# A hybrid attention and convolution block: the first stage in another order of blocks, halo in 16 transfers, mask rows in two pieces

### Which function is being tuned?

```python
n = rms_norm(h, mix_norm_g)                       # h: 4 x (16 meta + 4096) x 1024
z = n @ w_in                                      # 1696 columns
a, gate, c_q, c_kv, k_r = split(z, [512, 1024, 1408, 1664])
u = a * sigmoid(gate)                             # "gate units" in this text
u = causal_depthwise_conv(u, conv_w, conv_b)      # 31 taps
u = silu(layer_norm(u, conv_ln_g, conv_ln_b))
q = rms_norm(c_q, q_norm_g) @ w_uq                # 8 heads of 64 + 32 rotary
k_nope, v = rms_norm(c_kv, kv_norm_g) @ w_ukv
o = block_causal_attention(q, k, v, chunk_id)     # chunks of 64 frames
h = h + concat(rms_norm(u), rms_norm(o)) @ w_out
g, val = causal_depthwise_conv(rms_norm(h) @ w_ffn_up)   # 3 taps
h = rms_norm(h + (silu(g) * val) @ w_ffn_down)
```

### What was edited?

The blocks of stage 1 come in another order: two blocks of the other half, twelve own blocks, eight of the other half, the halo, six more of the other half, the meta rows, and the last four own blocks. The gate units of the first three segments then come one to a step behind the twelve own blocks, those of the halo next, those of the last segment at the end. The other half's blocks get two small transposed tiles of their own (nTp), which lie over the last two slices of the tap tile T, so those two slices are built late. The query part of the input weights is issued at the start, the gate part in steps 4 to 15 and not 11 to 18. The halo tile has another layout, with the channels of R in another order (rg), so that 16 transfers place it and not 64. The phase transfers of segment 0 are spread between the last block loads, those of segments 1 and 2 come ahead of the halo. The 17 mask rows go in a transfer of 16 rows and one of 1 row. The tap tile is built from step 19 and not from step 22.

```diff
+    A.lo = mark1 - 2 * 36 * 32 * 2
+    nTp = [A.up("nTp%d" % i, [128, 8, 128], BF) for i in range(2)]
...
-    uTh = A.up("uTh", [128, 4, 128], BF)
+    uTh = A.up("uTh", [128, 4, 4, 4, 8], BF)
...
+    B1 = [other_block(n) for n in range(2)] + [own_block(n) for n in range(12)] + [other_block(n) for n in range(2, 10)]
+    B1.append((xh_d, 0, 128, "halo", 0, None, -1, None, 0))
+    B1 += [other_block(n) for n in range(10, 16)]
+    B1.append((meta_d, 0, NMETA, "other", 16, NPRE, None, 16, None))
+    B1 += [own_block(n) for n in range(12, 16)]
...
-    for g in range(5, 10):
-        ntok = 128 if g == 5 else 512
+    NT_SLOT = [0, 1, 2, 1]
+    for k in range(3):
         for i in range(4):
-            GL.append((g, i, g - 6, ntok, group_last[g] + 5 + i))
+            GL.append((nTs[NT_SLOT[k]], at_block["own", 4 * k + 3], i, k, 512, at_block["own", 11] + 6 + 4 * k + i))
+    for i in range(4):
+        GL.append((nTs[0], at_block["halo", 0], i, -1, 128, GL[11][5] + 1 + i))
+    for i in range(4):
+        GL.append((nTs[NT_SLOT[3]], at_block["own", 15], i, 3, 512, at_block["own", 15] + 5 + i))
+    GLU_OF_SEG = [4, 8, 12, 20]
+    GLU_OF_HALO = 16
+    NWGLU = [4, 6, 7, 9, 10, 12, 13, 15]
...
     def on_dve(b):
-        return b < 17 and b % 2 == 1
+        return b < 14 and b % 2 == 1
...
+    def sp_phases(e, s, n0, count):
+        if n0 == 0:
+            e.wait_ge(s_glu, GLU_OF_SEG[s])
+        for n in range(n0, n0 + count):
+            f, gm = n // 4, n % 4
+            e.dma_start(R[f * 32:f * 32 + 32, 4 * gm:4 * gm + 4, s, 8:136], uT[gm * 32:gm * 32 + 32, :, s, f, :]).then_inc(s_rel[s], 16)
...
-        e.wait_ge(s_glu, 4)
+            if b >= 26:
+                sp_phases(e, 0, (b - 26) * 2, 2)
+        sp_phases(e, 1, 0, 16)
+        sp_phases(e, 2, 0, 16)
+        e.wait_ge(s_glu, GLU_OF_HALO)
         for f in range(4):
             for gm in range(4):
-                for i in range(4):
-                    e.dma_start(R[f * 32:f * 32 + 32, 4 * i + gm, :, 0:8],
-                                uTh[gm * 32:gm * 32 + 32, i, f * 32:f * 32 + 32].rearrange("c (s n) -> c s n", s=4)).then_inc(s_relh, 16)
-        for s in range(4):
-            e.wait_ge(s_glu, 8 + 4 * s)
-            for f in range(4):
-                for gm in range(4):
-                    e.dma_start(R[f * 32:f * 32 + 32, gm:16:4, s, 8:136], uT[gm * 32:gm * 32 + 32, :, s, f, :]).then_inc(s_rel[s], 16)
+                e.dma_start(R[f * 32:f * 32 + 32, 4 * gm:4 * gm + 4, :, 0:8].rearrange("c g s n -> c (g s) n"),
+                            uTh[gm * 32:gm * 32 + 32, f, :, :, :].rearrange("c i s n -> c (i s) n")).then_inc(s_relh, 16)
+        sp_phases(e, 3, 0, 16)
...
         for i in range(4):
             e.dma_start(KTs[i][64:96, :], krotT[:, :]).then_inc(s_msk, 16)
-            e.dma_start(KTs[i][96:113, :], maskk_d.ap()).then_inc(s_msk, 16)
-            e.dma_start(QTs[i][96:113, :, :].rearrange("p k c -> p (k c)"), maskq_d.ap()).then_inc(s_msk, 16)
+            for (r0, r1) in ((0, 16), (16, 17)):
+                e.dma_start(KTs[i][96 + r0:96 + r1, :], maskk_d.ap()[r0:r1, :]).then_inc(s_msk, 16)
+                e.dma_start(QTs[i][96 + r0:96 + r1, :, :].rearrange("p k c -> p (k c)"), maskq_d.ap()[r0:r1, :]).then_inc(s_msk, 16)
...
     def pool_program(e):
         e.memset(mhalf[:], -0.5).then_inc(s_mhalf, 1)
         e.dma_start(win[:, :, 1408:1696], win_d.ap()[:, :, 1408:1696], max_dma_last_dim=8192).then_inc(s_wkv, 16)
+        e.dma_start(win[:, :, 1024:1408], win_d.ap()[:, :, 1024:1408], max_dma_last_dim=8192).then_inc(s_wq, 16)
...
-            if t == 10:
-                e.dma_start(win[:, :, 1024:1408], win_d.ap()[:, :, 1024:1408], max_dma_last_dim=8192).then_inc(s_wq, 16)
-            if 11 <= t < 19:
-                e.dma_start(win[:, t - 11, 0:1024], win_d.ap()[:, t - 11, 0:1024], max_dma_last_dim=8192).then_inc(s_wglu, 16)
+            if t in NWGLU:
+                kc = NWGLU.index(t)
+                e.dma_start(win[:, kc, 0:1024], win_d.ap()[:, kc, 0:1024], max_dma_last_dim=8192).then_inc(s_wglu, 16)
...
-            if t == 22:
+            if t == 19:
                 e.wait_ge(s_wtab, 16)
                 e.wait_ge(s_cpat, 16)
-            if 22 <= t < 38:
-                e.tensor_tensor(T[:, t - 22, :, :], chan_eye.unsqueeze(1).broadcast_to([128, 36, 32]),
-                                wtab[:, t - 22, :].unsqueeze(2).broadcast_to([128, 36, 32]), ALU.mult).then_inc(s_T, 1)
+            if t == 36:
+                e.wait_ge(s_plat, units_of(at_block["other", 16])[-1] + 1)
+            if 19 <= t < 33 or t in (36, 37):
+                g = t - 19 if t < 33 else t - 22
+                e.tensor_tensor(T[:, g, :, :], chan_eye.unsqueeze(1).broadcast_to([128, 36, 32]),
+                                wtab[:, g, :].unsqueeze(2).broadcast_to([128, 36, 32]), ALU.mult).then_inc(s_T, 1)
```

More of the change, by code:

```diff
@@ L139, in build, with rg @@
     R = A.up("R", [128, 16, 4, 136], BF)
+    def rg(g):
+        return g % 4 * 4 + g // 4
     mark_R = A.lo
@@ L142, in build @@
     mark1 = A.lo
+    A.lo = mark1 - 2 * 36 * 32 * 2
+    nTp = [A.up("nTp%d" % i, [128, 8, 128], BF) for i in range(2)]
+    assert A.lo <= mark1
+    A.lo = mark1
     win = A.up("win", [128, 8, 1696], BF)
@@ L225, in sem, with other_block, own_block @@
         return es.enter_context(nc.semaphore(name))
[L228 to L237, removed]
+    def other_block(n):
+        return (xp_d, n * 128, 128, "other", n, n * 128, None, n, None)
+    def own_block(n):
+        return (xw_d, n * 128, 128, "own", n, KOWN + n * 128, n * 128, 17 + n, 1 + n)
+    B1 = [other_block(n) for n in range(2)] + [own_block(n) for n in range(12)] + [other_block(n) for n in range(2, 10)]
[3 more added lines that the diff above has]
+    B1 += [own_block(n) for n in range(12, 16)]
     NB1 = len(B1)
@@ L253, in units_of, with nT_of, nT_readers @@
         return [n for n in (kv_at.get(b), q_at.get(b)) if n is not None]
-    group_last = {}
-    for b, blk in enumerate(B1):
-        group_last[blk[4]] = b
+    at_block = {(blk[3], blk[4]): b for b, blk in enumerate(B1)}
+    NT_SLOT = [0, 1, 2, 1]
     GL = []
-    for g in range(5, 10):
-        ntok = 128 if g == 5 else 512
+    for k in range(3):
         for i in range(4):
-            GL.append((g, i, g - 6, ntok, group_last[g] + 5 + i))
+            GL.append((nTs[NT_SLOT[k]], at_block["own", 4 * k + 3], i, k, 512, at_block["own", 11] + 6 + 4 * k + i))
[6 more added lines that the diff above has]
+    NWGLU = [4, 6, 7, 9, 10, 12, 13, 15]
+    def nT_of(b):
+        _, _, nb, kind, n = B1[b][:5]
+        if kind == "own":
+            return nTs[NT_SLOT[n // 4]][:, :, n % 4 * 128:n % 4 * 128 + nb]
+        if kind == "halo":
+            return nTs[0][:, :, 0:nb]
+        return nTp[n % 2][:, :, 0:nb]
+    def nT_readers(b):
+        _, _, _, kind, n = B1[b][:5]
+        if kind == "other" and n >= 2:
+            return units_of(at_block["other", n - 2])[-1] + 1, 0
+        if kind == "halo":
+            return units_of(at_block["own", 3])[-1] + 1, 4
+        if (kind, n) == ("own", 12):
+            return units_of(at_block["own", 7])[-1] + 1, 8
+        return 0, 0
     def on_dve(b):
-        return b < 17 and b % 2 == 1
+        return b < 14 and b % 2 == 1
     def n_dve(b):
@@ L269, in n_act @@
         return b - n_dve(b)
-    STEPS1 = max(NB1 + 9, GL[-1][4] + 2)
+    STEPS1 = max(NB1 + 9, GL[-1][5] + 2)
     s_ident = sem("ident_loaded")
@@ L549, in sp_program @@
         e.dma_start(ident[:], ident_d.ap()).then_inc(s_ident, 16)
-        for b, (src, row, nb, r0, g, kcol, wcol, ck, cq) in enumerate(B1):
+        for b, (src, row, nb, kind, n, kcol, wcol, ck, cq) in enumerate(B1):
             if b >= NX:
@@ L558, in sp_program @@
             if b == 3:
+                e.dma_start(gq[:], gq_d.ap()).then_inc(s_gq, 16)
+            if b == 5:
                 e.dma_start(cpat[:], cpat_d.ap()).then_inc(s_cpat, 16)
                 e.dma_start(vecs[:], vecs_d.ap()).then_inc(s_vecs, 16)
-            if b == 24:
+            if b == 16:
                 e.dma_start(ropeq[64:128, :, :].rearrange("p k c -> p (k c)"), ropeq_d.ap()).then_inc(s_ropeq, 16)
-            if b == 5:
-                e.dma_start(gq[:], gq_d.ap()).then_inc(s_gq, 16)
-        e.wait_ge(s_glu, 4)
+            if b >= 26:
[3 more added lines that the diff above has]
+        e.wait_ge(s_glu, GLU_OF_HALO)
         for f in range(4):
             for gm in range(4):
-                for i in range(4):
-                    e.dma_start(R[f * 32:f * 32 + 32, 4 * i + gm, :, 0:8],
-                                uTh[gm * 32:gm * 32 + 32, i, f * 32:f * 32 + 32].rearrange("c (s n) -> c s n", s=4)).then_inc(s_relh, 16)
-        for s in range(4):
-            e.wait_ge(s_glu, 8 + 4 * s)
-            for f in range(4):
-                for gm in range(4):
```

(62 more changed lines are left out.)

### What does the profiler show before the change?

One profiled execution on the slowest core, in us unless ns is written; L12 is line 12 of the kernel. 1 busy time (PEld: TensorE's weight loads), 2 busy tenths in 40 slices (PEclk: granted clock), 3 DMA queues, 4 the chain that ended last, 5 costly groups with the idle time before them and its releaser, 6 DMA issues.

```text
span 1202.7 us, 26693 instructions; the slowest of 8 cores (1190.2 to 1202.7 us)
## 1 busy us (share of the span) xinstructions
PE 1061.5 (88%) x9015; PEld 583.3 (49%) x9124; DVE 688.2 (57%) x1197; ACT 730.0 (61%) x1175; POOL 367.1 (31%) x468
## 2 busy tenths in 40 slices
PE   2679999935888897899998998999999999999997
PEld 2445557913445454455554444444444444444443
DVE  3777763743455542543203996888888888822222
ACT  4766652547977886888995996555555555411111
POOL 3766633520211422333201222333333333300000
PEclk9989999866999998999998999999999999999999
DMA  8982115211111112110051771333223322223332
GB/s 235 194 221 89 38 12 88 65 27 13 14 14 14 14 7 53 30 37 29 24 120 39 231 223 44 58 64 65 53 53 53 54 53 37 70 71 105 123 123 88
DMA packets 92020, 88.53 MB, mean 74 GB/s; under 512 B 66320, under 2 KB 69392, under 8 KB 91628
## 3 DMA queue, kind: packets, MB, share of 16 engines
q1 hardware_dynamic: 81168, 64.58, 19.2%
q0 software_dynamic: 10720, 22.24, 11.3%
HBM read 86.84 MB, written 16.78 MB: 86 GB/s over the span
## 4 chain that ended last, share of the span: by engine, by line
PE 55%; SPq 26%; issue 7%; DVE 6%; POOL 2%; DMA 2%; ACT 1%; DVEq 0%; POOLq 0%; ACTq 0%
PE ps L1106 25%; SPq L590 15%; PE ps L1130 13%; PE ps L1018 6%; SPq L575 4%; PE ps L1045 4%; SPq L569 3%; SPq L595 2%; PE ps L843 2%; DMA win<-win 1%; DVE h L1614 1%; DVE n L1623 1%; SPq L599 1%; SPq L582 1%; PE ps L1073 1%
## 5 line engine op out<-in xcount | busy, mean ns | idle before, releaser
L1261 ACT ACTIVATE PT<-ps 128x1024 bf16<-128x1024 f32 x320 | 296.5, 1046 | 54.2 <-PE ps L1018 52.8
L1106 PE MATMUL ps<-nT,wup 128*128 128x512 bf16 x1374 | 306.2, 380 | 4.9 <-DVE acc L1637 2.9
L1106 PEld LDWEIGHTS ps<-nT,wup 128*128 128x128 bf16 x1408 | 135.3, 97 | 166.1 <-issue 5.7
L1313 ACT ACTIVATE acc<-ps,vecs 128x512 f32<-128x512 f32 x176 | 127.1, 773 | 136.7 <-PE ps L1106 136.7
L1018 PE MATMUL ps<-QT,KT 96*128 96x512 bf16 (+6 forms) x672 | 189.3, 370 | 16.9 <-DMA QT<-maskq 13.5
L1045 PEld LDWEIGHTS ps<-Vt,PT 128*128 128x128 bf16 (+1 forms) x2496 | 111.9, 98 | 102.4 <-issue 66.9
L1045 PE MATMUL ps<-Vt,PT 128*128 128x65 bf16 (+1 forms) x2496 | 132.7, 195 | 27.4 <-ACT PT L1261 11.8
L776 POOL TENSOR_TENSOR actT<-sg,acc 128x510 bf16<-128x510 f32 x88 | 95.5, 1086 | 198.2 <-ACT sg L1320 196.2
L1635 DVE SCALAR_TENSOR_TENSOR acc<-ps,vecs,acc 128x510 f32<-128x510 f32 x176 | 131.0, 744 | 43.1 <-ACT acc L1313 43.0
L1130 PE MATMUL ps<-wdn,actT 128*128 128x512 bf16 x690 | 151.4, 379 | 0.7
L1637 DVE SCALAR_TENSOR_TENSOR acc<-ps,vecs,acc 128x510 f32<-128x510 f32 x176 | 131.7, 748 | 18.3
(11 more groups left out here) (187 smaller groups left out, 1440.3 us busy)
## 6 DMA issues: line engine op xcount, KB each, us to landing
xt<-xw SPq DMA_DIRECT2D x32, 512.0 KB, 4.6
wup<-wup POOLq DMA_DIRECT2D x22, 512.0 KB, 5.1
xt<-xp SPq DMA_DIRECT2D x16, 512.0 KB, 9.0
h_spill<-h SPq DMA_DIRECT2D x64, 128.0 KB, 2.3
h1r<-h_spill SPq DMA_DIRECT2D x16, 512.0 KB, 4.3
out<-outs SPq DMA_DIRECT2D x15, 512.0 KB, 3.6
wdn<-wdn POOLq DMA_DIRECT2D x22, 256.0 KB, 5.8
swT<-R SPq DMA_DIRECT2D x256, 8.0 KB, 1.8
```

The lines of the kernel that those rows point to most:

```text
L1106: mm = e.matmul(ps[:, b0 + z, :], wups[j % 4][:, kc, z * 128:(z + 1) * 128], nT2[:, kc, k, 0:SEG], start=(kc == 0), stop=(kc == 7))
L1261: e.activation(PTs[g % 3][:nk, 0:w], ps[:nk, b0:b0 + 2, :].rearrange("p b c -> p (b c)")[:, 0:w], AF.Exp, scale=SCALE).then_inc(s_exp, 1)
L1313: e.activation(accs[m % 3][z][:], ps[:, up_bank(m) + z, :], AF.Identity, bias=vecs[:, V_FB + cc:V_FB + cc + 1], scale=vecs[:, V_FW + cc * ...
```

### How long did it take before?

| what | before |
|---|---|
| median of 3 runs | 1206.38 us (1203.28 to 1207.38) |
| profiled execution, its own time | 1204.22 us |
| its span, slowest core | 1202.7 us (cores: 1190.2 to 1202.7) |
| PE busy | 1061.5 us (88%) |
| ACT busy | 730.0 us (61%) |
| DVE busy | 688.2 us (57%) |
| POOL busy | 367.1 us (31%) |
| DMA queues of the hardware, packets | 81168 |
| halo transfers R<-uTh | 64 of 2.0 KB |
| gate weights win<-win in stage 1 | 8 of 256.0 KB |

### What did the forecast say?

It took the first stage (idle front, then full PE) and attention's start as bounds: 1206.4 - 8 (first stage) - 9 (mask wait) = 1189 us, 8 times in 10 between 1170 and 1205.

### Did it help?

The kernel needs nearly the same time, 0.26% more.

The changed kernel took 1208.26 us (median of 22 runs) against 1204.91 us for the kernel before, measured again beside it (22 runs): a ratio of 1.0026, 95% interval 1.0016 to 1.0035. It is slower by about 3 us where 17 us less was forecast, and it lies outside the forecast range of 1170 to 1205 us.

The account below looks back on a forecast made before the run.

Parts of the forecast that it names:

- the first stage 8 us shorter: First stage: 27 us off the full part against 19 us more in the front, net gain 8 us.
- a longer front: Start of the first stage: twelve own steps at 4.8 us against about 3.2 us, 12 x 1.6 = 19 us more.
- 27 us off the full part: First stage where PE is full: twelve pairs of own products move to the idle front, 12 x 2.28 = 27 us less.
- 9 us for the wait of the first score product: Attention's start: the 13.5 us wait for the query mask rows should go; 9 us counted as gain.
- ScalarE's swish: Attention's start: a swish precedes the first exponentials, so the 10.3 us wait on PT can grow.
- nothing later gives the gain back: After attention's start: nothing later returns the 9 us counted at the masks, because PE sets the end.
- transfers that leave SyncE earlier: Masks: 48 fewer halo transfers and two segments' phase transfers ahead of the halo let masks leave SyncE earlier.
- 4.8 us a step: Front: an own step, with six POOL instructions (4.0 us) and weights wanted earlier from a nearly full DMA, takes 4.8 us.
- the window that the prediction priced them by: Front: profile window [rows 1] giving POOL instructions 18.06/27 us each, so six in an own block take 4.0 us.
- The rival named: Slower end: POOL and DMA stretch own steps to 6 us, swish takes the whole mask wait; 1213 us; slower 0.09.

### Why was the prediction wrong?

**The main cause.** The change gains at the masks and loses more in the first stage. By the median over the cores it took 8.6 us off the stretch from the convolution's last product to the first score product (18.3 us to 9.7 us). But the first gate unit, the first of the work that fills PE, starts at 94.0 us and not at 78.2 us, and the last gate product at 215.2 us and not at 201.5 us. The first score product is 4.9 us later and the kernel 0.26% slower. Sending the mask rows in 16 and 1 alone, in the old order, gave 0.991 of the time before [0.9865, 0.9955], with the first score product at 250.4 us, 14.9 us earlier than with the whole change.

The prediction had the first stage 8 us shorter: a longer front (the steps up to step 19, with which the gate units begin in the new order) for 19 us, and 27 us off the full part (from step 19 on, where PE is nearly always busy). On core 0 the first stage is 14.5 us longer. Of that miss of 22.5 us the full part makes 14.1 us, by a term that the prediction left out, and the front 8.4 us. A light block below is one of the other half, with one latent product; an own block has two.

**The masks: right in size, half right in cause.** The prediction counted 9 us for the wait of the first score product, and 8.6 us came (13.4 us on core 0). It feared that ScalarE's swish (the silu after the convolution) would take part of the wait over in PE's wait for PT, the exponentials of the scores; that wait was 10.3 us before and 9.5 us after on core 0. It also said that nothing later gives the gain back, and that is wrong at the next step: PE then waits 3.8 us for DVE's statistics of the convolution (tile `wide`) before it transposes them. In the median over the cores the last of these transposes starts 8.8 us late (270.8 against 262.0 us) where the first score product was 4.9 us late. The wait comes with the split alone as well; in the kernel before it is not there after the first score product. It stands on all eight cores after the change, here on core 0 from 250 to 300 us (in total, times, longest):

```profile
PE ps L945 <- DVE wide L1482: 3.8, 1, 3.8
```

The prediction put the gain down to transfers that leave SyncE earlier. In the old order the split itself was enough: 18.0 us of issue became 10.8 us, from 225 to 235 us the DMA engines were 93% and not 41% busy, and the last row landed 16 us and not 39 us after the first issue. In the new order, with 17 rows again, only 2.2 to 3.7 us of the wait came back, so the earlier issue helps as well: the transfers still took 39 us, but the first was issued 13.4 us after the start of the last gate product and not 23.4 us (core 0). The Trainium skill, "DMA: Bandwidth & Descriptors", section "Why a DMA increments its semaphore by 16 and not by 1", says that a transfer is spread over the largest number of engines up to 16 that divides the slowest dimension of both its sides; 17 rows would have one engine and 16 rows sixteen. The trace agrees: the packets of the 17-row transfers go one at a time for 29.7 of 32 us, and with the split 15 or more are under way for half of the time.

**The front: the cost that was too low, for the wrong reason.** The prediction said that the twelve own blocks without gate would take 4.8 us a step, by POOL's six instructions (4.0 us) and some room for the loads, and so lengthen the front by 19 us. On core 0 PE's products of step 19 begin 27.4 us later (95.0 us against 67.6 us): 2.7 us at the first product, 5.2 us up to step 8, most of it one wait of 5.61 us for the query weights, and 19.5 us in steps 8 to 19, which take 5.1 us and not 3.3 us each. The first products of steps 8 and 19 before, then that wait and the first product of step 8 after:

```profile
30.85 1.14 PE L843 MATMUL ps<-win,nT 128*128 128x288 bf16 x8 [0.30 <-DVE nT L1405]
...
67.60 1.15 PE L843 MATMUL ps<-win,nT 128*128 128x288 bf16 x8
```

```profile
35.16 2.72 PE L880 MATMUL ps<-win,nT 128*128 128x384 bf16 x8 [5.61 <-DMA win<-win]
38.73 1.15 PE L880 MATMUL ps<-win,nT 128*128 128x288 bf16 x8
```

What sets the 5.1 us is not the work of an engine but a loop, seen on the timelines of PE, ACT, POOL and DVE on core 0 after the change:

```profile
67.40 2.44 PE L880 MATMUL ps<-win,nT 128*128 128x288 bf16 x16 [2.23 <-DVE latkv L1428]
...
68.69 0.38 ACT L1215 ACTIVATE junku<-ps 128x256 bf16<-128x256 f32 x1 [1.96 <-PE ps L880]
...
69.33 0.32 POOL L704 TENSOR_SCALAR statu<-statu 128x1 f32<-128x1 f32 x1 [1.02 <-ACT junku L1215]
69.80 0.57 POOL L706 TENSOR_TENSOR statu<-statu,mhalf 128x1 f32<-128x1 f32 x1
...
70.54 0.17 DVE L1420 TENSOR_TENSOR rtmp<-ps,csk 128x16 f32<-128x16 f32 x1 [0.97 <-POOL statu L706]
...
71.44 0.48 DVE L1428 SCALAR_TENSOR_TENSOR latkv<-ps,statu,gkv 128x256 bf16<-128x256 f32 x1
...
72.06 2.44 PE L880 MATMUL ps<-win,nT 128*128 128x288 bf16 x16 [1.23 <-DVE latkv L1428]
```

The product of 67.40 us is squared at 68.69, its root is taken by 70.37, DVE scales it out of PSUM by 71.92, and only then may the next block's product go into the same bank, at 72.06 us: 4.66 us, in which no engine is busy all the time. An own block has two products, and there are two banks, so each bank is wanted again one step later. A light block has one product, so its bank has two steps; and with a gate unit in each step the 6.7 us of the old order hid the loop. POOL was not the limit: from 60 to 90 us it is 65% busy, and its instructions take 0.48 us each there (19.49 us for 41), not the 0.67 us of the window that the prediction priced them by. That 4.8 us came near 5.1 us is luck.

Both losses of the front were tried. With four banks for these products and not two the steps went to 4.0 us and the first gate unit came 6.8 us earlier; with the query weights set to a constant and not loaded it came 3.5 us earlier; with both 12.8 us, at a ratio of 0.9901 to the kernel before. What sets the 4.0 us that are left was not tried: in such steps PE is 87%, POOL 83% and ACT 80% busy.

**The full part: the step that failed most.** The prediction took 12 x 2.28 = 27 us off it, since twelve pairs of own products leave it. It put at nothing the twelve light blocks that come in, each with a product of 1.14 us: 12 x (2.28 - 1.14) = 13.7 us. From step 19 to the start of the last gate product core 0 takes 120.7 us (95.0 to 215.7) and not 133.6 us (67.6 to 201.2): 12.9 us less. With the right size of this term alone the sum would have been 19 - 13.7 = 5 us more for stage 1, and the whole change about 4 us faster.

**The rival named was near.** The prediction's way to a slower end had own steps of 6 us and no gain at the masks. The steps took 5.1 us and the masks did give 8.6 us, but the full part gave half of what that sum granted it.

**Left open.** After the first score product the delay grows to 8.8 us in the median, and the last score product is only 2.9 us late, as is the end. So about 6 us came back within the attention; how was not followed.

### What carries over to other kernels?

Before work is moved into the idle time of a pipelined stage, ask what holds the stage there: if all engines have idle time, a loop through a buffer may set the step, and a block that uses that buffer twice has half the time for it; count the buffers by uses in a step. When blocks change places, take off what leaves and put on what comes in, on both sides. And time the parts of a change alone: here a gain of about 0.9% lay under a slightly larger loss.

### What did the runs show of the hardware that was not expected?

A transfer of 17 partitions is slow, and what is queued behind it waits. With the mask rows in transfers of 17 the last row landed 39 us after the first of the twelve issues (263.8 us against 224.6 us on core 0), in the old order and in the new one; in pieces of 16 and 1 it landed after 16 us. SyncE is held as well, but only once the queue is backed up: the first eight issues took 0.3 to 0.6 us each, the last four 1.3 to 4.6 us, a transfer of 32 rows (3.40 us) among them, while the twenty issues of the split took 0.2 to 0.6 us each but for one of 1.59 us. In the kernel before, the last mask issue ended at 242.6 us on core 0 and the product that waited started at 263.9 us; with the split the last issue ended at 234.8 us and nothing waited at 250.1 us.
